# Token factors by PE transposes, sums of squares in PSUM, 32 opening products, and wide head factors

**Trace summary.** How to read it: one execution, slowest core, us unless ns; L and a number is a source line. 1 busy time by engine, 2 the same in 40 slices (tenths; PEclk the granted TensorE clock), 3 DMA queues, 4 the chain that set the end, 5 groups by cost and what they waited for, 6 DMA issues and landing times.

```text
span 2481.1 us, 38182 instructions
## 1 busy us (share of the span) xinstructions
PE 2437.9 (98%) x12563; PEld 1965.7 (79%) x12563; DVE 1089.3 (44%) x1741; ACT 683.4 (28%) x1330; POOL 1821.2 (73%) x2371
## 2 busy tenths in 40 slices
PE   9999999999999999999999999999999999999998
PEld 7776777888888888877687888888888887778876
DVE  5657553224312124647735223421213717573475
ACT  4445232112201013526315111210102414323251
POOL 6688667878777778768766777877878666657654
PEclk9999999999999999999999999999999899989999
DMA  4233312232333323223421322223332222112201
GB/s 156 85 120 112 135 60 83 92 96 93 94 101 93 102 91 97 93 94 112 161 85 46 92 98 95 94 96 99 93 101 96 71 91 71 35 45 91 80 35 68
DMA packets 65525, 226.57 MB, mean 91 GB/s; under 512 B 7552, under 2 KB 14208, under 8 KB 64896
## 3 DMA queue, kind: packets, MB, share of 16 engines
q1 hardware_dynamic: 63824, 221.19, 27.7%
q10 hardware_dynamic: 1584, 3.86, 0.4%
HBM read 222.93 MB, written 2.10 MB: 91 GB/s over the span
## 4 chain that ended last, share of the span: by engine, by line
PE 42%; POOL 29%; issue 21%; DMA 2%; DVE 2%; POOLq 2%; ACT 1%; SPq 0%; DVEq 0%; ACTq 0%
PE ps L644 12%; PE ps L645 12%; PE ps L646 12%; POOL wlo L508 10%; POOL whi L506 8%; POOL raw L534 3%; POOL pool_tick L505 3%; POOL ada_acc L536 3%; DMA raw<-w_abc 2%; POOL prob L550 2%; PE ps L805 1%; PE ps L770 1%; POOLq L507 1%; PE ps L1239 1%; PE ps L698 1%
## 5 line engine op out<-in xcount | busy, mean ns | idle before, releaser
L508 POOL TENSOR_TENSOR wlo<-raw,whi 128x512 fp32r<-128x512 f32 (+1 forms) x700 | 935.1, 1336 | 55.9
L644 PE MATMUL ps<-h,whi 128*128 128x512 f32 (+1 forms) x1952 | 767.0, 393 | 9.2 <-POOL wlo L508 3.8
L646 PE MATMUL ps<-h,wlo 128*128 128x512 f32 (+1 forms) x1952 | 760.8, 390 | 0.0
L645 PE MATMUL ps<-h,whi 128*128 128x512 f32 (+1 forms) x1952 | 760.3, 390 | 0.0
L505 POOL TENSOR_TENSOR pool_tick<-one 128x1 f32<-128x1 f32 x700 | 158.1, 226 | 486.4 <-PE ps L646 422.5
L644 PEld LDWEIGHTS ps<-h,whi 128*128 128x128 f32 (+1 forms) x1952 | 366.0, 187 | 89.2 <-issue 6.6
L506 POOL CAST whi<-raw 128x512 fp32r<-128x512 f32 (+1 forms) x700 | 436.6, 624 | 0.0
L646 PEld LDWEIGHTS ps<-h,wlo 128*128 128x128 f32 (+1 forms) x1952 | 365.8, 187 | 78.2
L645 PEld LDWEIGHTS ps<-h,whi 128*128 128x128 f32 (+1 forms) x1952 | 366.1, 188 | 75.5
L644 PE MATMUL ps<-y,whi 128*128 128x512 f32 x608 | 238.1, 392 | 0.2
L646 PE MATMUL ps<-y,wlo 128*128 128x512 f32 x608 | 236.6, 389 | 0.0
(11 more groups left out here) (337 smaller groups left out, 3268.8 us busy)
## 6 DMA issues: line engine op xcount, KB each, us to landing
raw<-w SPq DMA_DIRECT2D x120, 512.0 KB, 3.5
raw<-w_abc SPq DMA_DIRECT2D x68, 512.0 KB, 3.5
raw<-w_ada SPq DMA_DIRECT2D x48, 512.0 KB, 3.6
raw<-w_gate SPq DMA_DIRECT2D x48, 512.0 KB, 3.5
raw<-w_in SPq DMA_DIRECT2D x44, 512.0 KB, 3.5
raw<-w_pac SPq DMA_DIRECT2D x16, 512.0 KB, 3.6
raw<-w_o SPq DMA_DIRECT2D x16, 512.0 KB, 3.5
raw<-w_out SPq DMA_DIRECT2D x16, 512.0 KB, 3.5
```

Source lines behind the costliest of these rows:

```text
L508: pool.tensor_tensor(wlo[:, s, r], raw[:, s, r], whi[:, s, r].bitcast(F32), ALU.subtract).then_inc(made, 1)
L644: nc.tensor.matmul(out, whi[:, s, w], moving[:, c, :], start=(c == 0), stop=False)
L645: nc.tensor.matmul(out, whi[:, s, w], rest[:, c, :], start=False, stop=False)
L646: last = nc.tensor.matmul(out, wlo[:, s, w], moving[:, c, :], start=False, stop=(c == n - 1))
```

**Old kernel.**

| What | Value |
| --- | --- |
| time, median of 3 runs | 2478.78 us (2478.59 to 2479.01) |
| the profiled execution: its own time, its span | 2482.86 us, 2481.1 us |
| granted TensorE clock, mean over the span | 0.991 |
| PE busy | 2437.9 us (98%) |
| POOL, DVE, ACT busy | 1821.2 (73%), 1089.3 (44%), 683.4 (28%) us |
| chain that ended last: PE, POOL, issue | 42%, 29%, 21% |
| records of the factor matmuls L706, L781, L1188 on PE | 120, 192, 160 |
| their weight loads, median ns: L706, L781, L1188 | 190, 137, 137 |
| transposes L770, weight load, median ns | 140 |
| start to start of the first unit's matmuls, 11.52 to 14.08 us, and from 14.76 us | about 0.43 us, about 0.23 us |
| first unit's matmul, length at 12.80 us and at 15.69 us | 0.63 us, 0.39 us |

**Computes.**

```python
def rms_norm(x, g):
    xf = x.astype(jnp.float32)
    y = xf * lax.rsqrt(jnp.mean(xf * xf, axis=-1, keepdims=True) + EPS)
    return (y * g.astype(jnp.float32)).astype(x.dtype)
...
    for l in range(DEPTH):                     # first block
        h = rms_norm(x, g_mix[l])
        proj = h @ w_in[l]
        ...
        y_a = mla_mixer(c_q, c_kv, k_r, g_q[l], g_kv[l], w_uq[l], w_ukv[l])
        ...
        y_b = dilated_mixer(q_b, k_b, qkv_b[:, :, 2])
        ...
        y_c = neighbourhood_mixer(qkv_c[:, :, 0], qkv_c[:, :, 1], qkv_c[:, :, 2], rpb[l])
        ...
        x = x + merged @ w_o[l]
        h = rms_norm(x, g_ffn[l])
        x = x + (jax.nn.silu(h @ w1[l]) * (h @ w3[l])) @ w2[l]
    return rms_norm(x, g_final)
...
        # second block
        q = _axial_rope(_rms_norm(q.reshape(b, s, N_Q_HEADS, HEAD_DIM), q_gain[l]), row_ang, col_ang)
        k = _axial_rope(_rms_norm(k.reshape(b, s, N_KV_HEADS, HEAD_DIM), k_gain[l]), row_ang, col_ang)
```

**Modification.** Five things are changed. A token's factor is transposed instead of multiplied (`spread`). The softmax factors of the first block's attentions A and B (`reciprocals`) and the head factors of the second block (`q_spread`) are first written by VectorE over 64 columns for each head, and TensorE then transposes two heads at once. The sums of squares of `square` are kept in a PSUM bank, and the entry uses them instead of one reduction. The opening products are 32 instead of 18.

```diff
-        WARM = 18
+        WARM = 32
...
             def spread(vals, col, bank):
                 for blk in range(NQB):
-                    last = nc.tensor.matmul(ps[bank][:, blk * P:(blk + 1) * P],
-                                            vals[:, col + blk:col + blk + 1].to_broadcast([P, P]), ident,
-                                            start=True, stop=True)
+                    last = nc.tensor.transpose(ps[bank][:, blk * P:(blk + 1) * P],
+                                               vals[:, col + blk:col + blk + 1].to_broadcast([P, P]), ident)
                 return last
...
                 def reciprocals(qb):
...
-                    for hh in range(n_heads):
-                        half = slice(HD * (hh % 2), HD * (hh % 2) + HD)
-                        last = nc.tensor.matmul(ps[r_bank][half, hh // 2 * P:(hh // 2 + 1) * P],
-                                                rden[:, hh:hh + 1].to_broadcast([P, HD]), ident, start=True, stop=True)
+                    for pair in range(n_heads // 2):
+                        two = slice(pair * P, (pair + 1) * P)
+                        last = nc.tensor.transpose(ps[r_bank][:, two], rden[:, two], ident)
                     last.then_inc(r_done, 1)
...
-                pe.wait_ge(rs_ready, rs_n.next())
-
                 def q_spread(t):
+                    pe.wait_ge(wide_ready, 5 * lay + t + 1)
                     for blk in range(NQB):
-                        for e in range(2):
-                            col = 10 * blk + 2 * t + e
-                            last = nc.tensor.matmul(ps[2 + t % 2][HD * e:HD * e + HD, blk * P:(blk + 1) * P],
-                                                    rs[:, col:col + 1].to_broadcast([P, HD]), ident,
-                                                    start=True, stop=True)
+                        two = slice(blk * P, (blk + 1) * P)
+                        last = nc.tensor.transpose(ps[2 + t % 2][:, two], (rden, rdens)[t % 2][:, two], ident)
                     last.then_inc(qb_done, 1)
...
             def squared(c):
-                nc.scalar.activation(s32[:, c, :], x[:, c, :], ACT.Square).then_inc(sq_ready, 1)
+                to = ps[7][:] if c == 0 else s32[:, c, :]
+                nc.scalar.activation(to, x[:, c, :], ACT.Square).then_inc(sq_ready, 1)
...
                 dve.wait_ge(sq_ready, sq_n.next())
                 if c > 0:
-                    to = sq_sum[:] if c == DC - 1 else s32[:, 0, :]
-                    added = nc.vector.tensor_tensor(to, s32[:, 0, :], s32[:, c, :], ALU.add)
+                    to = sq_sum[:] if c == DC - 1 else ps[7][:]
+                    added = nc.vector.tensor_tensor(to, ps[7][:], s32[:, c, :], ALU.add)
...
-                        nc.vector.reciprocal(rden[:, 0:n_heads], den[:, last // n_heads % 2, 0:n_heads]).then_inc(rden_ready, 1)
+                        step(nc.vector.reciprocal(rinv[:, 0:n_heads], den[:, last // n_heads % 2, 0:n_heads]))
+                        nc.vector.tensor_copy(rden[:, 0:width].rearrange("p (h e) -> p h e", e=HD),
+                                              rinv[:, 0:n_heads].unsqueeze(2).to_broadcast([P, n_heads, HD])).then_inc(rden_ready, 1)
...
-            dve.wait_ge(sq_ready, sq_n.next(DC))
-            nc.vector.tensor_reduce(sq_sum[:], s32[:].rearrange("p c t -> p t c"), AX_X, ALU.add).then_inc(sum_ready, 1)
+            for c in range(DC):
+                square(c)
...
+                def widened(t):
+                    to = (rden, rdens)[t % 2][:].rearrange("p (b e c) -> p b e c", b=NQB, e=2)
+                    each = rs[:].rearrange("p (b k) -> p b k", k=10)[:, :, 2 * t:2 * t + 2].unsqueeze(3)
+                    nc.vector.tensor_copy(to, each.to_broadcast([P, NQB, 2, HD])).then_inc(wide_ready, 1)
+
+                for t in range(2):
+                    widened(t)
...
                         nc.vector.tensor_tensor(qk2[:, t, :], ps[2 + t % 2][:], qk2[:, t, :], ALU.mult).then_inc(fin_done, 1)
+                        if t < 3:
+                            widened(t + 2)
```

More of the change, by code:

```diff
@@ L81 @@
 N_V2 = 48
-STEPS_1 = (2 + 3 + 2 + 1 + 2 + 6 + NQB * B_HEADS + 2 + NQB * C_HEADS + DC
+STEPS_1 = (2 + 3 + 2 + 1 + 2 + 8 + 6 + NQB * B_HEADS + 2 + NQB * C_HEADS + DC
            + 2 * (DC - 2) + 3)
@@ L235, in build @@
         rhead = own("rhead", [P, 8])
+        rinv = own("rinv", [P, 8])
         den = own("den", [P, 2, 8])
-        rden = own("rden", [P, 8])
+        rden = own("rden", [P, T])
         one = own("one", [P, 1])
@@ L338, in build @@
         qb_done = sem("qb_done")
+        wide_ready = sem("wide_ready")
         ch_done = sem("ch_done")
@@ L2138, in _ @@
                 nc.vector.tensor_scalar(var[:, 0:40], nt[:, 0:40], 1.0 / HD, EPS, ALU.mult, ALU.add).then_inc(var_ready, 1)
-                roots(40)
+                roots(40, signal=False)
                 dve.wait_ge(post_done, post_n.next())
                 nc.vector.tensor_copy(v2[:], ps[7][:].rearrange("p (c e) -> p c e", e=P)).then_inc(fin_done, 1)
+                def widened(t):
[4 more added lines that the diff above has]
+                    widened(t)
                 def q_rest(t):
```

**Outcome.** The kernel needs nearly the same time, 0.29% more.

The kernel became 0.3% slower: 2486.51 us (median of 22 runs, 2480.94 to 2499.68) against 2480.99 us (2478.59 to 2483.86), a ratio of 1.0029 with a 95% interval of 1.002 to 1.0038. The forecast was 2467.5 us, worked out from the 2478.78 us of the first three runs. The runs also scatter more: over 18.7 us, where those of before lie within 5.3 us. The time of a run follows its granted TensorE clock: the two runs with a mean clock of 0.985 took 2497.08 and 2499.68 us, the two with 0.991 took 2481.38 and 2483.39 us.

What follows compares the result with a forecast made beforehand. TensorE, busy 98% of the span, was taken to bound the kernel. Head spreads 4.3 + token spreads 6.4 + softmax transposes 5 - wide write 7 + entry 2.7 = 11.4 us less; predicted 2467.5 us, range 2460 to 2475.

Steps and rivals of the forecast that it cites:

- the price of that write: Attentions A and B: VectorE's wide copy costs an estimated 0.55 us in each of 16 blocks, partly hidden; 7 us lost.
- 5 us coming back on TensorE: Attentions A and B: 192 records of about 53 ns become 48 transposes of about 105 ns; 5 us saved.
- The path to the other side: A and B: wide write also delays VectorE's maxima and evictions, about 2 us per block, giving 2492 us; slower 0.05.
- Head spreads: Second block: transposes replace 10 spreads of 16 records, each saving about 0.43 us; 4.3 us in all.
- Entry: Kernel start: 14 more products fill TensorE's idle gap, seven earlier additions replace the 7.56 us reduction; 2.7 us gained.
- Token spreads: Transposes replace 15 spreads of 8 records, each saving about 0.43 us; 6.4 us in all.

**Why the prediction was wrong.**

The forecast was 11.4 us less, and the kernel took 5.5 us more. The main cause is one part of the change, the wide write of the softmax factors in attentions A and B: VectorE copies each factor over 64 columns before TensorE transposes it. With the factors alone put back to narrow ones, one column for each head, the kernel took 2466.6 us.

**The step that failed** is the price of that write. The prediction said that a 128x512 copy took 0.69 us and estimated 0.55 us for each of 16 blocks, 7 us, with 5 us coming back on TensorE: 2 us lost. Measured with that part alone in the kernel before, it loses 19.2 us, and with that part alone taken out of the changed kernel the time falls by 19.9 us, from 2486.5 to 2466.6 us. The 0.69 us were those of a copy from PSUM. The new copy goes from SBUF to SBUF, and in B, where GpSimd is multiplying and adding the second block's `w_ada`, five of its eight copies in the changed kernel took 1.57 to 2.30 us; the other three took 0.29 us, and one of the eight in A took 1.84 us. With the same copy read from PSUM all of them took 0.42 us (0.69 us at twice the width), beside the same GpSimd work, and the kernel took 2470.7 us. That is the copy which the 0.69 us priced, and there the part cost 4.1 us (2470.7 against 2466.6 us), where 2 were forecast.

The Trainium skill has this in "SBUF — State Buffer", section "Who interferes with whom": VectorE and GpSimd share one pair of SBUF ports as an exclusive lock, a copy in a 2-port mode takes it, and whoever comes second "fully blocks". This case's trace agrees: 1.82 us beside 0.29 us, ending just after the GpSimd instruction. The Trainium skill's "VectorE: DVE Perf Modes", section "Why PSUM operands drop a tier", says that an operand in PSUM keeps a copy out of the 2-port mode. That also agrees: 0.42 us from PSUM, slower than the free copy from SBUF and the same each time.

**The clock was left out.** TensorE idles 1.89 to 3.21 us before the values of the five blocks with long copies, and in the trace of the changed kernel its clock, at 1.00 before, then falls to the lower of its two levels for a time. Two stretches of B by length, TensorE's busy time, clock and DMA:

```profile
160.00:164.00 4.00, 3.26 (x26) 0.57 0.34 123
176.00:180.00 4.00, 3.54 (x32) 0.71 0.48 131
```

24 matmuls took 2.80 us there where they took 1.48 us. With the wait filled by 8 useless products in three of B's four blocks the copies stayed slow, the clock stayed at 1.00 in B, and the kernel took 2477.1 us instead of 2486.5. So about 9.4 us of the 19.9 us between the whole change and the kernel with narrow factors are clock, and the rest is mainly the wait. The trace gives much the same: over the four stretches of 20 us that hold most of B the clock was 0.86, 0.97, 0.83 and 0.85, so 9.8 us of full clock are missing, and TensorE's matmuls waited 12.0 us longer for the factors (14.8 against 2.8 us). It is a matter of chance in each block how long GpSimd's instruction still has to run, and so how often the clock falls. That fits the scatter of the runs (18.7 us in 22 runs with the change, 3.4 us in four with the narrow factors put back), but only one execution of each kernel was traced, so it isn't shown.

**The path to the other side** that the prediction named was near, but not the one that came: it saw VectorE held up in all 16 blocks for 2 us each by its own longer work. The hold came from GpSimd, in B above all, and the clock about doubled the loss.

The trace of before held a warning. In the view of groups by line and form, it shows two forms of one VectorE subtraction (busy us, mean ns of one, idle before):

```profile
L1746 DVE TENSOR_TENSOR y<-rdens,y 128x256 fp32r<-128x256 f32 x8 | 10.9, 1359 | 7.0 <-ACT y L1365 7.0
L1746 DVE TENSOR_TENSOR y<-out_g,y 128x512 fp32r<-128x512 f32 x8 | 5.9, 739 | 1.4 <-ACT y L1365 1.4
```

With half the elements, the form that runs in attention B (the first) took nearly twice the time of the other, which runs in the second block. Single ones in B took 0.65 to 2.75 us, and the five over 1 us end 0.48 to 0.51 us behind a GpSimd instruction that was running when they started: an operation from SBUF to SBUF was being held up in that very stage already.

**The other terms.** Everything but the softmax factors gained 14.9 us, against 13.4 forecast.
- Head spreads: 7.5 us rather than 4.3, and the term was mis-sized. The prediction counted the weight loads alone (0.85 against 0.42 us). Measured from the matmul before to the matmul behind, less a usual step of 0.23 us, each of the ten spreads fell from 1.11 us (2034.67 to 2036.01 us of before, below) to 0.36 us (2049.35 to 2049.94 us of after). What the 0.26 us are that the old spread cost beyond its weight loads is not shown. The wide copies here took 0.42 to 1.52 us, and, as forecast, a unit of matmuls hid them.

```profile
2034.67 0.39 PE L646 MATMUL ps<-h,wlo 128*128 128x512 f32 x1
2034.98 1.09 PE L1188 MATMUL ps<-cst,rs 128*64 128x128 f32 x16
2036.01 0.50 PE L644 MATMUL ps<-h,whi 128*128 128x512 f32 x1
```

- Entry: 1.5 us rather than 2.7, by the last matmul ahead of the first token spread (28.76 instead of 30.22 us). The two gains that the prediction named, nine matmuls at 0.2 us and the wait of 1.57 us for the sum, come to 3.4 us; why it counted 2.7 it didn't say. The first unit then began 0.46 us later (11.00 instead of 10.54 us), and the second waited 0.84 us for GpSimd's cut. The mechanism was right: from 10.5 to 15 us the granted clock rose from 0.62 to 1.00, and the wait for the sum went.
- Token spreads: what is left, 14.9 - 7.5 - 1.5 = 5.9 us, stands against 6.4 forecast. Each of the six that lie between two units of matmuls fell from 1.03 to 0.58 us from the matmul before to the matmul behind, which is 0.45 us saved, where 0.43 were forecast. They weren't run by themselves, and the sums of squares in PSUM are within that remainder.

**What to carry to other kernels.**

Price a new VectorE instruction by rows with its operands in the same memories and in the same stage: a copy from PSUM says nothing of a copy from SBUF to SBUF beside a busy GpSimd, and an operation that takes longer in one stage than a larger form of it elsewhere is the sign to look for. Where TensorE waits for such an instruction, keep its source in PSUM, or keep the factors narrow and let TensorE repeat them: here 2466.6 us with the factors narrow, 2470.7 us with them wide by way of PSUM, 2486.5 us with them wide from SBUF. Count a wait of some 2 us on TensorE with the slower matmuls that can follow it, and check the granted clock of the stretch rather than of the whole kernel.

**What the runs showed of the hardware that was not expected.**

- A VectorE copy of 128x256 took 0.29 us with no GpSimd instruction running and 1.82 us when it started 0.22 us behind a GpSimd instruction of 1.89 us; from PSUM it took 0.42 us beside the same instruction.
- The kernel got 9.4 us faster with 24 more matmuls in each layer whose results nobody uses, because the clock stayed at its full level in attention B.
- A float32 spread of 64-wide columns between float32r matmuls cost 1.11 us where its weight loads sum to 0.85 us; four transposes in the same place cost 0.36 us.
